# A third place for split weights, loads and chunks in another order, and the norms' roots on columns of tokens

### Which function is being tuned?

```python
def first_block(x, p, ...):
    h = rmsnorm(x, attn_pre_g)
    proj = h @ w_in                       # q, k, v of compressed, selected, windowed and sliding attention
    mix = concat([o_nsa, o_swa]) @ w_o
    x = x + rmsnorm(mix, attn_post_g)
    h = rmsnorm(x, mlp_pre_g)
    a, u = split(h @ w_gate_up)           # 2 x 2816 columns
    y = (gelu(causal_dwconv(a, conv_w, conv_b)) * u) @ w_down
    x = x + rmsnorm(y, mlp_post_g)
    return x + (p @ w_ple) * sigmoid(x @ w_ple_gate)

def hybrid_layer(x, ...):                 # twice
    h = rms_norm(x, norm_g)
    q, k, v, gate_a, u_b, gate_b, q_idx, k_idx, w_idx, merge = split(h @ w_in)
    q = rope(rms_norm(q)); k = rope(rms_norm(k)); q_idx = rope(q_idx); k_idx = rope(k_idx)
    attn = indexer_sparse_attention(q, k, v, q_idx, k_idx, w_idx, k_top=128)
    y_a = (attn * silu(gate_a)) @ w_a
    y_b = (multiscale_pool(u_b, ...) * silu(gate_b)) @ w_b
    g_a, g_b = split(sigmoid(merge))
    return x + (g_a * y_a + g_b * y_b) @ w_out
```

### What was edited?

A third place for a split unit is made out of memory that is free at the time, and used for one unit each of the MLP, of the embedding gate and of each hybrid layer; GpSimd fills it without waiting for TensorE to release anything of the unit two before it. The first two weight loads are put between the loads of x. Two constant tables are loaded after the first squares. ScalarE's exponentials and copies are interleaved block by block. The norms' sums of squares become columns with one token per partition; root and reciprocal are taken on those columns, and products of the broadcast column with the identity spread the result back over the partitions. In the hybrid layers the lead of the second layer is reordered, the first gate and the first output unit go through their chunks in another order, and the scaling of the keys and the first normalized chunks change places.

```diff
+        extra = ExitStack()
+        query_high = sb("query_high", [P, DC, P], F32R, extra)
+        query_low = sb("query_low", [P, DC, P], F32R, extra)
+        extra.close()
...
+        MLP_EXTRA = U_GU + 2
+        PLE_EXTRA = U_PLE + PLE_C + 2
+        QUERY_EXTRA = [U_LAYER + l * L_UNITS + 2 for l in range(LAYERS)]
+        def extra_part(n, low, k, count=1):
+            if n in QUERY_EXTRA:
+                return (query_low if low else query_high)[:].rearrange("p k m -> p (k m)")[:, k * P:(k + count) * P]
+            c = 20 if n == MLP_EXTRA else 16
+            return (actl if low else acth)[:, c + k // 4, k % 4 * P:(k % 4 + count) * P]
...
-                lead = rest + named("ga0") + two[0:2] + named("ga1") + two[2:4] + score_first + named("ga2")
-                lead += [("weighted", 0)] + two[4:] + named("ga3 mg0 mg1")
+                lead = rest + named("ga0 ga1") + two[0:1] + named("ga2") + score_first + two[1:2] + [("weighted", 0)]
+                lead += named("ga3") + two[2:3] + named("mg0") + two[3:] + named("mg1")
...
             for c in range(4):
+                if c % 2 == 0:
+                    sp.dma_start(raw[c // 2][:], io["w"][FIRST[c // 2]]).then_inc(*tick(f"raw_in{c // 2}", c // 2, 16))
                 sp.dma_start(x[:, 2 * c:2 * c + 2, META:T], io["x"][:, 2 * c:2 * c + 2, :])\
...
-            for p in range(2):
-                sp.dma_start(raw[p][:], io["w"][FIRST[p]]).then_inc(*tick(f"raw_in{p}", p, 16))
...
+            def split_extra(n):
+                pool.wait_ge(ty.sem(f"raw_in{n % 2}"), 16 * (n // 2) + 16)
+                parts = [(raw[n % 2][:, c:c + PIECE].rearrange("p k m -> p (k m)"), extra_part(n, False, c, PIECE),
+                          extra_part(n, True, c, PIECE)) for c in range(0, DC, PIECE)]
+                for full_, high, _ in parts:
+                    ins = pool.tensor_scalar(high, full_, 1.0, 0.0, ALU.mult, ALU.add)
+                ins.then_inc(ty.sem("unit_high"), 1)
+                pool.wait_ge(ty.sem("unit_high"), n + 1)
+                for full_, high, low in parts:
+                    ins = pool.tensor_tensor(low, full_, high.bitcast(F32), ALU.subtract)
+                ins.then_inc(ty.sem("unit_split"), 1)
...
-            with pool.Fori(9, U_PLE // 2) as i:
+            with pool.Fori(9, MLP_EXTRA // 2) as i:
+                for s in range(2):
+                    split(i, s, False)
+            split_extra(MLP_EXTRA)
+            split(MLP_EXTRA // 2, 1, False)
+            with pool.Fori(MLP_EXTRA // 2 + 1, U_PLE // 2) as i:
...
+            def token_sums(tag, src, outs, start=True, stop=True):
+                for t, out in enumerate(outs):
+                    mm = pe.matmul(out, src[:, t * P:(t + 1) * P], ones[:, 0:1], start=start, stop=stop)
+                return mm
-            def sum_added(tag, out, src):
+            def sum_added(tag, src):
                 pe.wait_ge(*at("squares_added", (tag, DC - 1)))
-                for o, s in zip(out, src):
-                    mm = pe.matmul(o, ones, s, start=True, stop=True)
-                mm.then_inc(*tick("squares_summed", (tag, DC - 1)))
+                token_sums(tag, src, [X[:, 0, t:t + 1] for t in range(QT)])\
+                    .then_inc(*tick("squares_summed", (tag, DC - 1)))
+            def spread_root(tag):
+                pe.wait_ge(*at("token_rstd", tag))
+                for t in range(QT):
+                    mm = pe.matmul(X[:, 0, t * P:(t + 1) * P], small[:, 13, t:t + 1].to_broadcast([P, P]), ident,
+                                   start=True, stop=True)
+                mm.then_inc(*tick("rstd_spread", tag))
...
+                def first_gate():
+                    high, low = weights_of(L_GA)
+                    pe.wait_ge(*at("q_raw", (l, 6)))
+                    for k in range(DC):
+                        pe.wait_ge(*at("h_low", (tag, k)))
+                        for tok, (lo, n) in enumerate(cols2(l)):
+                            mm = three(G[:, tok, 0:n], high[:, k], low[:, k], hh[:, k, lo:lo + n],
+                                       hl[:, k, lo:lo + n], k == 0, k == DC - 1)
...
                 whole(L_V, S0, 72)
-                qunit(0, G, at("k_raw", l))
-                pe.wait_ge(*at("rms_tok", l))
-                plain(X, bones, probs2[:, 0, :]).then_inc(*tick("k_squares", l))
+                pe.wait_ge(*at("k_raw", l))
+                pe.wait_ge(*at("layer_rstd", tag))
+                for j in range(QT + 1):
+                    t0 = rows2(j)[0]
+                    mm = pe.matmul(X[:, 0, 310 + j:311 + j], probs2[:, 0, t0:t0 + P], bones[:, 0:1], start=True, stop=True)
+                mm.then_inc(*tick("k_squares", l))
+                qunit(0, G)
+                pe.wait_ge(*at("k_token", l))
+                spread_halves(k_tok[2]).then_inc(*tick("k_spread", l))
...
-                    for tok, (lo, n) in enumerate(cols2(l)):
-                        for k in range(DC):
+                    last = DC - 1 if m == 0 else DC
+                    for chunks in (range(last), range(last, DC)):
+                        for tok, (lo, n) in enumerate(cols2(l)):
+                            for k in chunks:
...
             for i in range(len(jobs1) + 3):
+                exps = REP if 1 <= i <= len(jobs1) else 0
+                first = REP if i in fills1 else 2
+                for r in range(min(first, exps)):
+                    exped1(i - 1, r)
                 if i >= 3:
                     mix_out(i - 3)
-                if 1 <= i <= len(jobs1):
-                    exped1(i - 1)
                 for f in fills1.get(i, ()):
                     fill1(f)
-                if 2 <= i < len(jobs1) + 2:
-                    turned_out(i - 2)
+                blocks = len(blocks1(jobs1[i - 2][0], jobs1[i - 2][2])) if 2 <= i < len(jobs1) + 2 else 0
+                for b in range(max(blocks, exps - first)):
+                    if b < blocks:
+                        turned_out(i - 2, b)
+                    if first + b < exps:
+                        exped1(i - 1, first + b)
...
             def norm(tag, src, normed, cols, gain, out=None, then=None):
+                r = X[:, 0, :]
                 dve.wait_ge(*at("rms", tag))
-                dve.reciprocal(r, r).then_inc(*tick("rstd", tag))
-                dve.wait_ge(*at("rstd", tag))
+                dve.reciprocal(small[:, 13, 0:QT], small[:, 12, 0:QT]).then_inc(*tick("token_rstd", tag))
+                dve.wait_ge(*at("rstd_spread", tag))
```

More of the change, by code:

```diff
@@ L482, in build @@
         rms_tok, r_tok, eps_tok, index_tok = (small[:, 12 + n, 0:QT + 1] for n in range(4))
+        k_tok = [small[:, n, 0:QT + 1] for n in range(3)]
         def turned_of(c):
@@ L608, in _ @@
                         pool.wait_ge(*at("ple_part_in", (u, c)))
-                split((U_PLE + u) // 2, u % 2, False)
-            with pool.Fori(U_LAYER // 2, UNITS // 2) as i:
-                for s in range(2):
-                    split(i, s, False)
+                if U_PLE + u == PLE_EXTRA:
+                    split_extra(PLE_EXTRA)
+                else:
+                    split((U_PLE + u) // 2, u % 2, False)
+            for l, n in enumerate(QUERY_EXTRA):
+                for s in range(2):
+                    split(n // 2 - 1, s, False)
+                if l:
+                    pool.wait_ge(*at("gated_a", (l - 1, plans[l - 1]["slots"] - 1)))
+                split_extra(n)
+                split(n // 2, 1, False)
+                with pool.Fori(n // 2 + 1, (n + L_UNITS) // 2 - 1) as i:
+                    for s in range(2):
+                        split(i, s, False)
         @block.tensor
@@ L630, in unit, with unit_extra @@
                 mm.then_inc(ty.sem("unit_used"), 1)
+            def unit_extra(n, out, k, rhs_high, rhs_low):
+                for t, (w, a) in enumerate(((False, rhs_high), (False, rhs_low), (True, rhs_high))):
+                    mm = pe.matmul(out, extra_part(n, w, k), a, start=k == 0 and t == 0, stop=k == DC - 1 and t == 2)
+                return mm
             def turned(out, rows, n, id_):
@@ L643, in sum_squares, with spread_halves @@
                     mm.then_inc(*tick("squares_summed", (tag, k)))
-            def sum_added(tag, out, src):
-                pe.wait_ge(*at("squares_added", (tag, DC - 1)))
-                for o, s in zip(out, src):
-                    mm = pe.matmul(o, ones, s, start=True, stop=True)
-                mm.then_inc(*tick("squares_summed", (tag, DC - 1)))
-            pe.wait_ge(*at("const_in", 0))
-            sum_squares("pre", [X[:, 0, :]], lambda k: [tmp[:, k % 2, 0:S]])
+            def token_sums(tag, src, outs, start=True, stop=True):
+                for t, out in enumerate(outs):
+                    mm = pe.matmul(out, src[:, t * P:(t + 1) * P], ones[:, 0:1], start=start, stop=stop)
+                return mm
+            def sum_added(tag, src):
+                pe.wait_ge(*at("squares_added", (tag, DC - 1)))
```

(117 more changed lines are left out.)

50 lines of the change are left out of this document (31 added, 19 removed).

### What does the profiler show before the change?

One profiled execution on the slowest core, in us unless ns is written; L12 is line 12 of the kernel. 1 busy time (PEld: TensorE's weight loads), 2 busy tenths in 40 slices (PEclk: granted clock), 3 DMA queues, 4 the chain that ended last, 5 costly groups with the idle time before them and its releaser, 6 DMA issues.

```text
span 1663.6 us, 26739 instructions
## 1 busy us (share of the span) xinstructions
PE 1544.9 (93%) x9622; PEld 1283.2 (77%) x9622; DVE 953.7 (57%) x2013; ACT 507.3 (30%) x1244; POOL 1081.0 (65%) x1700
## 2 busy tenths in 40 slices
PE   4989888969999999997999999999999989999999
PEld 3866544847777777885798988788999887788999
DVE  5444665166676763007587778863447778874241
ACT  3243565231111111003256233332125523333200
POOL 6452400738999998876987656445888754455685
PEclk8998998989999999998999999999999989999999
DMA  6111000212222223221222222111222211121223
GB/s 218 64 54 35 27 1 1 71 43 82 88 85 88 87 88 105 98 90 63 83 77 77 69 69 68 52 52 58 89 90 76 77 56 60 39 70 58 77 90 102
DMA packets 37350, 119.55 MB, mean 72 GB/s; under 512 B 5376, under 2 KB 7552, under 8 KB 36992
## 3 DMA queue, kind: packets, MB, share of 16 engines
q1 hardware_dynamic: 35824, 115.74, 21.0%
q10 hardware_dynamic: 1424, 2.41, 0.4%
HBM read 116.02 MB, written 2.10 MB: 71 GB/s over the span
## 4 chain that ended last, share of the span: by engine, by line
PE 72%; DVE 9%; POOL 9%; issue 5%; ACT 4%; DMA 1%; SPq 0%; POOLq 0%; DVEq 0%; ACTq 0%
PE ps L622 58%; POOL wlo L563 6%; PE ps L635 3%; PE ps L995 2%; PE ps L775 2%; POOL whi L559 2%; PE ps L709 2%; PE ps L1070 2%; ACT probs L1250 1%; PE ps L1065 1%; DVE score L2020 1%; PE ps L1045 1%; DVE score L2019 1%; DVE probs L2038 1%; POOL wvl L581 1%
## 5 line engine op out<-in xcount | busy, mean ns | idle before, releaser
L563 POOL TENSOR_TENSOR wlo<-raw,whi 128x256 fp32r<-128x256 f32 x768 | 622.4, 841 | 16.0
L559 POOL TENSOR_SCALAR whi<-raw 128x256 fp32r<-128x256 f32 x768 | 364.9, 501 | 390.6 <-PE ps L622 375.4
L622 PE MATMUL ps<-hh,whi 128*128 128x264 f32 (+2 forms) x1752 | 584.1, 333 | 36.0 <-POOL wlo L563 14.8
L622 PE MATMUL ps<-hl,whi 128*128 128x264 f32 (+2 forms) x1752 | 568.9, 325 | 0.0
L622 PE MATMUL ps<-hh,wlo 128*128 128x264 f32 (+2 forms) x1752 | 567.5, 324 | 0.0
L622 PEld LDWEIGHTS ps<-hh,whi 128*128 128x128 f32 x1752 | 334.8, 191 | 95.3 <-POOL wlo L563 35.3
L622 PEld LDWEIGHTS ps<-hh,wlo 128*128 128x128 f32 x1752 | 335.1, 191 | 27.0
L622 PEld LDWEIGHTS ps<-hl,whi 128*128 128x128 f32 x1752 | 334.8, 191 | 25.5 <-issue 2.1
L622 PE MATMUL ps<-plain_high,whi 128*128 128x264 f32 (+2 forms) x320 | 92.4, 289 | 6.2 <-POOL wlo L563 5.9
L622 PE MATMUL ps<-plain_low,whi 128*128 128x264 f32 (+2 forms) x320 | 90.5, 283 | 0.0
L622 PE MATMUL ps<-plain_high,wlo 128*128 128x264 f32 (+2 forms) x320 | 90.4, 283 | 0.0
(11 more groups left out here) (295 smaller groups left out, 2605.1 us busy)
## 6 DMA issues: line engine op xcount, KB each, us to landing
raw<-in_w SPq DMA_DIRECT2D x200, 512.0 KB, 3.3
x<-in_x SPq DMA_DIRECT2D x4, 512.0 KB, 7.5
out<-x SPq DMA_DIRECT2D x8, 256.0 KB, 6.7
raw<-in_w SPq DMA_DIRECT2D x12, 128.0 KB, 2.4
raw<-in_w SPq DMA_DIRECT2D x4, 384.0 KB, 3.3
cw_k<-in_cw1k SPq DMA_DIRECT2D x1, 1024.0 KB, 5.3
cw_v<-in_cw1v SPq DMA_DIRECT2D x1, 1024.0 KB, 7.2
raw<-in_w SPq DMA_DIRECT2D x4, 256.0 KB, 3.1
```

The costliest lines, as they stand in the source:

```text
L559: ins = pool.tensor_scalar(whi[s][:, c:c + PIECE], raw[s][:, c:c + PIECE], 1.0, 0.0, ALU.mult, ALU.add)
L563: ins = pool.tensor_tensor(wlo[s][:, c:c + PIECE], raw[s][:, c:c + PIECE], whi[s][:, c:c + PIECE].bitcast(F32), ALU.subtract)
L622: mm = pe.matmul(out, lhs, rhs, start=start and n == 0, stop=stop and n == 2)
```

### How long did it take before?

| | before |
|---|---|
| median of 3 runs | 1662.67 us |
| the profiled execution's own time | 1665.39 us |
| its span in the profile | 1663.6 us |
| TensorE matmul busy | 1544.9 us (93%) |
| GpSimd busy | 1081.0 us (65%) |
| VectorE busy | 953.7 us (57%) |
| ScalarE busy | 507.3 us (30%) |
| mean granted TensorE clock | 0.965 |

### What was predicted before the run?

TensorE was taken to bound the kernel, busy 1544.9 of 1663.6 us, so only its roughly 118 us of idle time could go. The terms summed to 34 us, of which 28 us were kept: 1635 us, range 1620 to 1650.

### Faster or slower?

The edit hardly moved the run time (-0.3%).

The changed kernel takes 1659.24 us (median of 7 runs, 1656.52 to 1663.13), against 1662.67 us (median of 7, 1660.14 to 1666.03) before: a ratio of 0.997 with a 95% interval of 0.9955 to 0.9984. It is faster, by about 5 us going by the ratio, and far from the 1635 us predicted.

The account below looks back on a forecast made before the run.

Parts of the forecast that it names:

- In each hybrid layer an extra query unit, a shorter chain on VectorE and reordered units should give 4 us: Keys and queries of both hybrid layers: extra query unit, shorter VectorE chain, reordered units; 4 us each, 8 us for both.
- the strongest way to the other side: ScalarE's new order and inserted TensorE products make waits as long as those removed, clock drops: about 1668 us; slower 0.02.
- new waits and slower splits: Whole kernel: splits slowed by VectorE and new waits give some back, so 28 us are kept of 34 us.
- The start: Value weights' 15.0 us wait: first load ahead of x starts GpSimd some 8 us sooner, about half the wait: 7 us.
- The third place: MLP: removes 3.14 us wait, starts later splits one unit ahead, 6 us together; embedding gate: 4 us beyond the norm.
- the later splits: MLP: GpSimd's later splits start one unit ahead, where TensorE is idle 6.7 us of 265 us; part of 6 us.
- the shorter reciprocal: Before the embedding gate: the same reciprocal on columns of tokens, among 6.1 us of waits, gives 3 us.
- The norm behind the output projection: Holds TensorE 7.8 us; its 3.35 us reciprocal nearly vanishes on columns, a spread product and hop come back: 3 us.
- The attention: First block: interleaving exponentials and copies shortens some of 18.5 us waits for ScalarE's copies, delays the probabilities: 3 us.

### Why was the prediction wrong?

The prediction was 1635 us, a gain of 28 us; measured were 1659.24 us and a gain of about 5 us by the ratio. The main cause is in the two hybrid layers: in each of them TensorE stood 4.7 us for a reciprocal of 0.11 us that VectorE had queued behind other work. The changed kernel loses there what it wins elsewhere: in the traces it is 19.0 us ahead at the first hybrid layer and 8.9 us ahead at the end. With the hybrid layers' norms alone put back to rows of tokens the kernel took 1642.9 us, a ratio to the kernel before of 0.9864 where the changed kernel has 0.997.

**The step that failed: "In each hybrid layer an extra query unit, a shorter chain on VectorE and reordered units should give 4 us".** The stretches from the keys to the queries grew from 60.85 to 69.29 us and from 56.10 to 64.04 us. VectorE's chain did become shorter, by 12.3 us of busy time in the first of them (48.48 to 36.18 us). But of the 4.2 us that TensorE was idle there before, only 1.3 us were a wait for VectorE's finished queries, and 2.8 us were for the low halves of weights (us, times, longest):

```profile
PE ps L622 <- POOL wlo L563: 2.8, 2, 1.8
PE ps L995 <- DVE qi L2044: 1.3, 1, 1.3
```

The change put a product that spreads the key's reciprocal into TensorE's stream behind the first query unit, and on VectorE put that reciprocal, 0.11 us long, behind a low half that needs a high half, which ScalarE makes only after it has copied out that same query unit. TensorE stood for 4.7 us in each layer. Over the 7.8 us from the first of these waits on, the granted clock was 0.63 of full speed, that is for most of the time the level of 1.2 GHz instead of 2.4 GHz. With that one reciprocal moved ahead of the low half, and nothing else, the wait was gone, the first stretch (from the end of the key unit on) fell from 68.00 to 61.50 us and the second from 65.21 to 58.57 us, and the kernel took 1646.67 us, ratio 0.9894. So some 12.6 us of the loss (0.997 - 0.9894, of 1660 us) is the order of two instructions on VectorE. What then remains of the loss in these stretches is 1.9 and 0.4 us, in which TensorE's own work is longer than before; with the norms on rows of tokens it is gone (59.65 and 58.16 us, against 59.57 and 58.20 us before). It goes with the columns and the 12 products a layer that spread them; that part was not isolated. The extra query unit gave nothing: with all third places taken away these stretches took 68.11 and 65.14 us, and with rows of tokens they equalled the kernel before.

The prediction did name products inserted into TensorE's stream as the strongest way to the other side, but as a loss of the whole gain with a small chance, and it took off 6 us for new waits and slower splits together. The two layers' stretches alone cost 16.4 us.

**The start, forecast at 7 us, gave 2.7 us (30.85 to 28.12 us).** That GpSimd would finish sooner was right; it was done with the three value weights at 18.61 us instead of 30.75 us. The step missed was what is next in line: the sum of squares with one-column products. Four of them per chunk, with the squares as weights, took 1.7 us a chunk and 13.8 us in all, against 9.65 us of TensorE time before with one product of 512 columns. With that norm alone put back to rows the value products started at 24.98 us, 5.9 us sooner than in the kernel before, and the kernel took 1655.93 us. The Trainium skill, page "TensorE: Matmul & The Clock Gate", section "LDWEIGHTS (loading the stationary operand)", says that a weight load is timed by its columns, not by its rows. The traces agree: in the kernel before, a load of 128 columns took 193 ns in the mean over 64 rows and 191 ns over 128 rows, and one of 32 columns 110 ns. A product with one column of results still loads 128 columns of weights here, in two loads; the 64 loads at the start took 13.72 us, one every 214 ns, at a granted clock of 1.00.

**The third place was right in the first block.** In the MLP 6 us were forecast; the stretch from the first MLP matmul to the down projection fell from 288.4 to 284.1 us, 4.3 us. The wait of 3.1 us went, but of the 2.9 us forecast for the later splits only 0.5 us came (265.0 to 264.5 us from the third unit on), as GpSimd was already the slower side there, busy 250 of 265 us, and stayed so. At the embedding gate 3 us for the shorter reciprocal and 4 us for the third place were forecast and 7.3 us came (79.53 to 72.21 us). With the third places alone taken away the kernel took 1666.96 us, ratio 1.0004 and no faster than before, and the time from the down projection to the first hybrid layer's sums grew by 6.6 us. So nearly all of the 7.3 us belongs to the third place and little to the shorter reciprocal: the sum came out by two errors that cancel.

**The norm behind the output projection was about right:** 3 us forecast, 2.0 us in the trace (11.28 to 9.29 us). The reciprocal fell from 3.35 to 0.18 us, and a spread of 1.16 us with its hop came in; the table load of 1.28 us ahead of the root stayed.

**The attention came near its number, 3 us forecast and 2.6 us in the trace (260.9 to 258.3 us from the value products to the output projection), but by luck.** Waits for ScalarE's copies fell by 10.6 us (18.5 to 7.9 us), and waits for VectorE's probabilities, whose exponentials now come later, grew by 12.0 us (7.8 to 19.8 us). The forecast had named this trade, with a gain left over; in the traces TensorE's idle time in the stretch grew, from 32.3 to 35.2 us. What fell was its busy time, 228.6 to 223.1 us, with a granted clock of 0.95 instead of 0.91. This part wasn't run alone. With the same order of exponentials and copies, the stretch took between 258.3 and 263.0 us in the traces of the five kernels that have it, so no gain is shown.

Two gains were not forecast one by one: with the last chunk of the first output unit put off for both halves, the waits for it of 1.6 and 1.4 us vanished, and the stretches with it are 2.8 and 1.7 us shorter. This part was not run alone either.

### What carries over to other kernels?

A value that is spread by a product puts TensorE, which takes its products in the order of the program, behind everything that stands ahead of that value on the other engines; trace the chain to it, not the length of its own instruction, and issue the tiny instruction that another engine waits for first. A sum over partitions as one-column products was cheap once, after the squares had been added up (1.05 us for 512 tokens), and dear when it was repeated per chunk (1.7 us each). A spare place for a split weight paid where TensorE had waited for that unit at the start of a burst (3.1 us at the MLP, up to 5.2 us at the embedding gate). In the hybrid layers it gave nothing, neither beside the wait for the reciprocal nor, with the norms back on rows, without it.

### What did the runs show of the hardware?

- A wait of TensorE can cost more than its length: with 4.7 us of idle time its stretch was 6.5 us longer, as the spread behind it (12 matmuls in the trace) took 3.04 us instead of 1.63 us and the next matmuls of 264 columns 420 ns instead of 280 ns.
- The same program spreads by 6.6 us between executions in step with the mean granted clock: 1656.5 us at 0.974, 1659.2 us at 0.971, 1663.1 us at 0.968. In the attention stretch, with the same instructions, the clock from 222 us on was 0.92 in the trace of the changed kernel and 0.85 in that of the kernel with its hybrid norms on rows, which came out of it 4.0 us later.
- A reciprocal of 4 columns took 0.18 us and of 512 columns 3.35 us on VectorE; a sum of squares of 512 tokens as four one-column products took 1.7 us per chunk where it was repeated for eight chunks, with TensorE busy throughout and a granted clock of 1.00, and 1.05 us in the single sum of the later norm. Why the repeated ones are slower is not shown.
